# Self-attention with plain transposes and late row factors, and a last norm in token halves

### What does this kernel compute?

```python
def banded_window_attention(q, k, v, radius):
...
    s = jnp.where(valid, s, NEG_BIG)
    m = jnp.max(s, axis=-1, keepdims=True)
    p = jnp.exp(s - m)
    denom = jnp.sum(p, axis=-1, keepdims=True)
    o = jnp.einsum('...nqk,...nkd->...nqd', p, vn) / denom
...
def second_block(x, mem, positions, norm_mix_g, w_in, conv_w, conv_b, rg_a_w, rg_a_b, rg_x_w, rg_x_b,
...
    for l in range(DEPTH):
        xn = rmsnorm(h, norm_mix_g[l])
        proj = xn @ w_in[l]
...
        q = rope(q.reshape(B, S, N_ATTN_HEADS, HEAD_DIM), positions)
        k = rope(k.reshape(B, S, N_ATTN_HEADS, HEAD_DIM), positions)
        v = v.reshape(B, S, N_ATTN_HEADS, HEAD_DIM)
        attn = dilated_mixture_attention(q, k, v).reshape(B, S, ATTN_WIDTH)
...
        h = h + jnp.concatenate([attn, rec], axis=-1) @ w_out[l]
...
        hid = jnp.square(jax.nn.relu(rmsnorm(h, norm_mlp_g[l]) @ w_mlp_in[l]))
        h = h + hid @ w_mlp_out[l]
    return rmsnorm(h, norm_final_g).astype(x.dtype)
```

### What does the change do?

In self-attention the row of exponentials goes through a plain transpose as soon as it is there, and `inv_diag` is gone. VectorE writes the reciprocal of each sum 64 columns wide into `inv_wide`. After every eighth item TensorE transposes `inv_wide` into bank 2 (four transposes), ScalarE copies that into `o_rows`, VectorE multiplies the value product by it (`normed_output`), and the high and low parts of the output are taken from the result. The last MLP group's down projection makes panel 7 in two halves of 256 tokens, with statistics, factors and scaling of each half by themselves, and 16 stores of half size in place of 8.

```diff
         prob_a = at("prob_a", P_BUFS // 2 * LAT, R_ADA + 8 * KB)
         prob_b = at("prob_b", P_BUFS // 2 * LAT, R_XC)
         stat = at("stat", 3 * P_BUFS, R_ADA + 16 * KB)
-        inv_diag = at("inv_diag", P_BUFS * P, R_ADA + 17 * KB)
+        inv_wide = [at(f"inv_wide{b}", LAT, R_MORE + 9728 + 2 * KB * b) for b in range(2)]
+        o_rows = [at(f"o_rows{b}", LAT, R_ADA + (17 + 2 * b) * KB) for b in range(2)]
         prob_t = [[at("prob_t00", LT * LAT, R_H + 32 * KB), at("prob_t01", LT * LAT, R_ADA)],
                   [at("prob_t10", LT * LAT, R_G + 24 * KB), at("prob_t11", LT * LAT, R_G + 32 * KB)]]
 
...
@@ -625,10 +630,12 @@
                     sp.wait_ge(lo_done, (i - 1) * RING + s + 1)
                     sp.dma_start(raw[:, s * PANEL:(s + 1) * PANEL],
                                  panels[ds(i * RING + s, 1)].rearrange("a p n -> (a p) n")).then_inc(raw_ready[s], 16)
-            for kc in range(KC):
-                sp.wait_ge(xn_ready, norms[7].xn0 + kc + 1)
-                sp.dma_start(out[0, :, kc * LAT:(kc + 1) * LAT], x_lat[:, kc * LAT:(kc + 1) * LAT]).then_inc(out_done, 16)
-            sp.wait_ge(out_done, 16 * KC)
+            for h in range(2):
+                for kc in range(KC):
+                    sp.wait_ge(xn_ready, norms[7].xn0 + h * KC + kc + 1)
+                    sl = slice(kc * LAT + h * TH, kc * LAT + (h + 1) * TH)
+                    sp.dma_start(out[0, :, sl], x_lat[:, sl]).then_inc(out_done, 16)
+            sp.wait_ge(out_done, 16 * 2 * KC)
 
 
         @block.gpsimd
@@ -998,6 +1005,16 @@
                     if o >= 2:
                         follow(o - 2)
                 follow(KC - 2)
+                if m.n == 7:
+                    act.wait_ge(sum_done, 7 * (KC - 1) + KC - 3)
+                    for h in range(2):
+                        act.wait_ge(half_evac, h + 1)
+                        x = x_lat[:, (KC - 1) * LAT + h * TH:(KC - 1) * LAT + (h + 1) * TH]
+                        act.activation(squares[(KC - 1) % 2][:, h * TH:(h + 1) * TH], x, ACT.Square).then_inc(half_sq, 1)
+                        act.wait_ge(half_stats, h + 1)
+                        act.activation(rms[:, 2 * h:2 * h + 2], apart_means()[:, 2 * h:2 * h + 2], ACT.Sqrt, bias=eps_t)\
+                            .then_inc(half_root, 1)
+                    return
                 follow(KC - 1)
 
             def head_out(j):
...
@@ -1343,10 +1360,21 @@
                 act.activation(dst[:, 0:kt, it * P:(it + 1) * P], bank(2 + m % 2, kt * P).rearrange("p (j i) -> p j i", j=kt),
                                ACT.Copy).then_inc(a_copied, 1)
 
+            def factor_rows(c):
+
+                act.wait_ge(inv_spread, c + 1)
+                if c >= 2:
+                    act.wait_ge(mix_ready, SELF["s0"] + c - 1)
+                act.activation(o_rows[c % 2][:, :], bank(2), ACT.Copy).then_inc(inv_copied, 1)
+
             def merged(A, c):
 
-                act.wait_ge(a_values, 2 * c + 2 if A is SELF else A["h0"] + c + 1)
-                act.activation(outputs_of(A)[0][:, c * LAT:(c + 1) * LAT], bank(4 + c % 2), ACT.Copy).then_inc(ohi_done, 1)
+                if A is SELF:
+                    act.wait_ge(o_normed, c + 1)
+                else:
+                    act.wait_ge(a_values, A["h0"] + c + 1)
+                src = o_rows[c % 2][:, :] if A is SELF else bank(4 + c % 2)
+                act.activation(outputs_of(A)[0][:, c * LAT:(c + 1) * LAT], src, ACT.Copy).then_inc(ohi_done, 1)
 
             def self_attention():
 
...
@@ -1861,10 +1890,40 @@
                             add_squares(norms[(3, 7)[G["layer"] - 1]], o)
                     if G["layer"] == 1:
                         mix_parts(KC - 1)
+                    else:
+                        last_output_and_norm()
                     return
                 with dve.Fori(0, KC // RING) as i:
                     for c in range(RING):
                         output(i * RING + c, c)
+
+            def last_output_and_norm():
+
+                def evacuate(h):
+                    dve.wait_ge(half_done, h + 1)
+                    x = x_lat[:, (KC - 1) * LAT + h * TH:(KC - 1) * LAT + (h + 1) * TH]
+                    dve.tensor_tensor(x, bank((6, 4)[h], TH), x, ALU.add).then_inc(half_evac, 1)
+
+                def factor(h):
+                    dve.wait_ge(half_root, h + 1)
+                    dve.reciprocal(rms[:, 2 * h:2 * h + 2], rms[:, 2 * h:2 * h + 2]).then_inc(half_inv, 1)
+
+                def scaled(h, k0, k1):
+                    dve.wait_ge(half_rows, h + 1)
+                    for kc in range(k0, k1):
+                        if kc == KC - 1:
+                            dve.wait_ge(half_evac, h + 1)
+                        x = x_lat[:, kc * LAT + h * TH:kc * LAT + (h + 1) * TH]
+                        dve.scalar_tensor_tensor(x, x, norms[7].A[0](kc), bank(2 * h, TH), ALU.mult, ALU.mult).then_inc(xn_ready, 1)
+
+                evacuate(0)
+                factor(0)
+                scaled(0, 0, 2)
+                evacuate(1)
+                scaled(0, 2, 7)
+                factor(1)
+                scaled(0, 7, KC)
+                scaled(1, 0, KC)
 
             def log_sigmoids():
 
@@ -2240,19 +2299,31 @@
                         row = prob_row(N - 1, A["keys"])
                         total, inv = stat[:, P_BUFS + sl:P_BUFS + sl + 1], stat[:, 2 * P_BUFS + sl:2 * P_BUFS + sl + 1]
                         dve.wait_ge(a_exp, N)
-                        link(dve.reciprocal(inv, total))
                         if A is SELF:
-                            dve.tensor_scalar(inv_diag[:, sl * P:(sl + 1) * P], ident[:, :], inv, None, ALU.mult).then_inc(a_prob, 1)
+                            c, i = divmod(n - 1, 8)
+                            if i == 0 and c >= 2:
+                                dve.wait_ge(inv_spread, c - 1)
+                            dve.reciprocal(inv_wide[c % 2][:, i * 64:(i + 1) * 64], total.broadcast_to([P, 64])).then_inc(a_prob, 1)
                         else:
+                            link(dve.reciprocal(inv, total))
                             dve.tensor_scalar(row, row, inv, None, ALU.mult).then_inc(a_prob, 1)
                     if A is SELF:
                         between_items(n)
+                    if A is SELF and n % 8 == 0 and n in (16, 24):
+                        normed_output(n // 8 - 2)
                     if A is SELF and n % 8 == 6 and n >= 16:
                         low_output(A, n // 8 - 2)
                     if A is CROSS and n == 14:
                         low_output(A, 0)
                 for c in range(2 if A is SELF else 1, HEADS):
+                    if A is SELF:
+                        normed_output(c)
                     low_output(A, c)
+
+            def normed_output(c):
+                dve.wait_ge(a_values, 2 * c + 2)
+                dve.wait_ge(inv_copied, c + 1)
+                dve.tensor_tensor(o_rows[c % 2][:, :], bank(4 + c % 2), o_rows[c % 2][:, :], ALU.mult).then_inc(o_normed, 1)
 
             def low_output(A, c):
                 if A is SELF and c == 0:
...
@@ -2260,7 +2331,8 @@
                 dve.wait_ge(ohi_done, A["s0"] + c + 1)
                 sl = slice(c * LAT, (c + 1) * LAT)
                 hi, lo = outputs_of(A)
-                dve.tensor_tensor(lo[:, sl], bank(4 + c % 2), hi[:, sl].bitcast(f32), ALU.subtract).then_inc(mix_ready, 1)
+                src = o_rows[c % 2][:, :] if A is SELF else bank(4 + c % 2)
+                dve.tensor_tensor(lo[:, sl], src, hi[:, sl].bitcast(f32), ALU.subtract).then_inc(mix_ready, 1)
 
             def rg_convolution(c):
                 dve.wait_ge(win2_evac, c + 1)
...
@@ -2661,7 +2732,50 @@
                     for s in range(RING):
                         panel(i, s)
 
+            def last_down(G):
+
+                f_end = G["f0"] + G["g"] + 2
+
+                def half(h, k0, k1):
+                    return panel_product(3, (6, 4)[h], g_hi, g_lo, [(0, h * TH, TH)], n_k=G["g"], at_=hidden_at, k0=k0, k1=k1)
+
+                def stats(h):
+                    pe.wait_ge(sum_done, 7 * (KC - 1) + KC - 2)
+                    for t in (2 * h, 2 * h + 1):
+                        pe.matmul(bank(2 * t + 1, 1), act_a[:, t * P:(t + 1) * P], ones_k[:, 0:1], start=True, stop=False)
+                    pe.wait_ge(half_sq, h + 1)
+                    for t in (2 * h, 2 * h + 1):
+                        ins = pe.matmul(bank(2 * t + 1, 1), squares[(KC - 1) % 2][:, t * P:(t + 1) * P], ones_k[:, 0:1], start=False, stop=True)
+                    ins.then_inc(half_stats, 1)
+
+                def rows(h):
+                    pe.wait_ge(half_inv, h + 1)
+                    for t in (2 * h, 2 * h + 1):
+                        ins = spread(bank(2 * h, P, t % 2 * P), t)
+                    ins.then_inc(half_rows, 1)
+
+                for o in range(KC):
+                    c = o % RING
+                    pe.wait_ge(up_evac, f_end - (1 if c < 2 else 0))
```

(50 more changed lines are left out.)

### What does the profiler show before the change?

The page is one execution under the profiler, slowest core; times in us unless marked ns, Lnnn a source line. Parts: engine busy times, 40 slices in busy tenths (PEclk is TensorE's granted clock), DMA queues, the critical chain, the costliest instruction groups (busy, mean ns, idle before and its releaser), DMA issues.

```text
span 1992.4 us, 26587 instructions
## 1 busy us (share of the span) xinstructions
PE 1955.5 (98%) x9702; PEld 1652.6 (83%) x9702; DVE 992.9 (50%) x1535; ACT 829.4 (42%) x1283; POOL 904.5 (45%) x658
## 2 busy tenths in 40 slices
PE   8999999999999999889999999999999999999998
PEld 7999999999988885557888888877867878888886
DVE  5879877657456304884313112368864562112123
ACT  6325243434355235563422224457565453232231
POOL 1357565656424331553454454655722345453542
PEclk9999999999999999989999999999999999999999
DMA  8234343433312121002232332332211123232321
GB/s 352 89 110 172 125 149 119 156 131 124 116 64 74 63 64 42 22 22 90 85 102 88 105 105 85 107 136 85 95 64 43 64 85 106 77 113 85 106 85 63
DMA packets 53345, 197.71 MB, mean 99 GB/s; under 512 B 6048, under 2 KB 6656, under 8 KB 51456
## 3 DMA queue, kind: packets, MB, share of 16 engines
q1 hardware_dynamic: 52096, 191.47, 27.7%
q10 hardware_dynamic: 1152, 4.92, 0.7%
HBM read 194.27 MB, written 2.10 MB: 99 GB/s over the span
## 4 chain that ended last, share of the span: by engine, by line
PE 90%; DVE 5%; ACT 1%; DMA 1%; issue 1%; POOL 0%; SPq 0%; DVEq 0%; ACTq 0%
PE ps L2375 49%; PE ps L2557 13%; PE ps L2594 8%; PE ps L2389 3%; PE ps L2364 2%; PE ps L2363 2%; PE ps L2362 2%; PE ps L2966 1%; PE ps L2786 1%; PE ps L2777 1%; PE ps L2856 1%; DVE ada_prod L1490 1%; PE ps L2953 1%; PE ps L2984 1%; PE ps L3116 1%
## 5 line engine op out<-in xcount | busy, mean ns | idle before, releaser
L664 POOL TENSOR_TENSOR wlo<-raw,whi 128x512 fp32r<-128x512 f32 x488 | 669.5, 1399 | 876.1 <-ACT whi L718 847.6
L718 ACT ACTIVATE whi<-raw 128x1024 fp32r<-128x1024 f32 x244 | 253.6, 1053 | 264.8 <-PE ps L2375 175.7
L2375 PE MATMUL ps<-h_hi,whi 128*128 128x512 f32 (+2 forms) x952 | 351.1, 384 | 0.0
L2375 PE MATMUL ps<-h_hi,wlo 128*128 128x512 f32 (+2 forms) x952 | 347.5, 380 | 0.0
L2375 PE MATMUL ps<-h_lo,whi 128*128 128x512 f32 (+2 forms) x952 | 346.9, 379 | 0.0
L672 POOL TENSOR_TENSOR wlo<-raw,whi 128x512 fp32r<-128x512 f32 x108 | 160.6, 1501 | 122.1 <-ACT whi L896 121.7
L2375 PEld LDWEIGHTS ps<-h_hi,whi 128*128 128x128 f32 x952 | 175.1, 188 | 34.6 <-issue 1.9
L2375 PEld LDWEIGHTS ps<-h_lo,whi 128*128 128x128 f32 x952 | 174.7, 188 | 34.2 <-issue 1.9
L2375 PEld LDWEIGHTS ps<-h_hi,wlo 128*128 128x128 f32 x952 | 174.8, 188 | 32.4
L2375 PE MATMUL ps<-g_hi,whi 128*128 128x512 f32 x432 | 168.0, 389 | 0.0
L2375 PE MATMUL ps<-g_lo,whi 128*128 128x512 f32 x432 | 168.0, 389 | 0.0
(11 more groups left out here) (496 smaller groups left out, 3736.4 us busy)
## 6 DMA issues: line engine op xcount, KB each, us to landing
raw<-panels SPq DMA_DIRECT2D x280, 512.0 KB, 3.3
ada_w<-ada_t SPq DMA_DIRECT2D x56, 512.0 KB, 3.9
ada_f<-ada_p SPq DMA_DIRECT2D x8, 1024.0 KB, 19.5
x_lat<-x_t SPq DMA_DIRECT2D x2, 1024.0 KB, 7.1
out<-x_lat SPq DMA_DIRECT2D x8, 256.0 KB, 2.2
x_ctx<-ctx_t SPq DMA_DIRECT2D x2, 512.0 KB, 8.2
cond_b<-cond SPq DMA_DIRECT2D x1, 1024.0 KB, 27.3
x_ctx<-mem_t ACTq DMA_DIRECT2D x1, 1024.0 KB, 4.7
```

The costliest lines, as they stand in the source:

```text
L664: ins = pool.tensor_tensor(wlo[:, sl], raw[:, sl], whi[:, sl].bitcast(f32), ALU.subtract)
L718: act.activation(whi[:, sl], raw[:, sl], ACT.Copy).then_inc(hi_done, 1)
L2375: ins = pe.matmul(bank(banks + b, n), wt[:, w], a[:, at_(kc, c0):at_(kc, c0) + n], start=kc == k_start and j == 0, stop=kc == n_k - 1 and ...
```

### What were the times without the change?

| what | value |
|---|---|
| time, median of 3 runs | 1992.84 us (1992.39 to 1995.32) |
| the profiled execution: own time, span | 1994.19 us, 1992.4 us |
| busy over the span | PE 98%, PEld 83%, DVE 50%, ACT 42%, POOL 45% |
| 1445.0 to 1529.6 us (self-attention with what is laced into it), 84.6 us | PE 82.16 us, DVE 45.52, ACT 52.48, POOL 12.51; clock 1.00 |
| 1980.6 to 1992.4 us (after the last product), 11.8 us | PE 2.79 us, DVE 6.23, ACT 0.89; clock 0.66 |

### What was predicted before the run?

The prediction took TensorE, 97% busy, to bound self-attention. It summed 7.5 us from that stage and 1.5 us from the last norm to 9 us saved: 1984 us, range 1979 to 1990.

### Did it help?

About level: a run takes 0.25% more time than it did.

The changed kernel took 1997.62 us (median of 19 runs, 1995.7 to 2001.09) against 1991.85 us for the kernel before beside it (1989.74 to 1996.69). The ratio is 1.0025, 95% interval 1.0019 to 1.0031: slower by about 5 us, where 9 us less had been forecast.

A forecast was written before the change was run, and what follows sets the result against it.

The forecast's parts named there:

- A plain transpose frees about 0.6 us of TensorE time per row: Self-attention, TensorE: a row of four plain transposes needs about 0.5 us, where products with the diagonal took 1.08 us.
- The stage gives back 7.5 us, since plain groups take 5.3 us: Self-attention: groups without value products or memory keys fall from 6.3 to 5.3 us; the stage gives back about 7.5 us.
- That wait: Self-attention: at each spread TensorE waits for the copy of the row before last; no size given.
- VectorE loses a 0.29 us product per row and has room: Self-attention, VectorE: a product of 0.29 us per row goes away, so VectorE has room.
- The clock falls when the stream is thinned: 2005 us, and a chance of 0.05 to be slower: Self-attention: waits bring TensorE to 1.2 GHz; half the stage so costs over 20 us, time 2005 us; chance of slower 0.05.
- The last norm in halves saves 1.5 us: Kernel's end: the last scaled chunk ends near 1988.2 instead of 1989.76, 1.5 us saved.
- 16 us less matmul work: Self-attention, TensorE: some 18 us less work over 32 rows, the four spreads add 2 us; not all 16 come out.

### Why was the prediction wrong?

**The main cause is TensorE's clock in self-attention.** In the changed kernel the granted clock fell three times from 1.00 to 0.5, and equal work took 6.6 us longer. With thirteen unused matmuls in TensorE's longest waits, and nothing else changed, the clock stayed at 1.00, self-attention fell from 90.3 to 83.6 us, and the kernel's ratio to the kernel before from 1.0025 to 0.9988. The attention part alone gave 1.0022, the last norm alone 0.9992. That is why the kernel got slower; that it would not have been 9 us faster at full clock either has other causes, told below.

What the prediction said, step by step:

- *A plain transpose frees about 0.6 us of TensorE time per row.* Right. Two transposed rows take 1.09 us, where two products with the diagonal took about 2.2.
- *The stage gives back 7.5 us, since plain groups take 5.3 us.* Wrong, and the first of the two steps that failed. At full clock the stage took 83.6 us against 83.9: 0.3 us. In the prediction's own terms, 0.5 us had been forecast ahead of the first value product, 1.5 us between the first two and 5.5 us net behind them; measured were 1.0 us lost, 0.5 us lost and 1.8 us gained. Of the three groups of four rows without value product or memory keys, all put at 5.3 us, two hold a spread (the four transposes of the row factors behind every eighth row); they took 8.1 and 7.2 us, where the old ones had taken 6.2 and 6.1. The third took 5.8 us for 6.3. In these traces TensorE works in order: at the spread it stands until ScalarE has copied the row before last (at the third spread, until VectorE has written the last reciprocal), and the next scores stand behind it. With the spread moved behind the second score row of the next group, TensorE reached the next scores 5.1 us sooner over three groups, and 1.9 us came back in the groups behind them. That wait had been named, but no size was put on it.
- *VectorE loses a 0.29 us product per row and has room.* Wrong in size. A reciprocal written 64 columns wide took 0.55 us, against 0.16 + 0.33 us for the narrow reciprocal and the product with the identity that it replaced: 17.6 us in all for 15.6. The four products that now normalise the outputs, 0.68 us each, come on top. Reciprocals one column wide took back 0.18% of the time, some 3.6 us. At full clock they made the way to the first three spreads and the first value product 2.3 us shorter, and the twice as many transposes that they need in the spreads took back 1.7 us of it. The wait for a copy ahead of the first spread fell with them from 1.94 to 0.71 us, but not for this reason alone: with wide reciprocals it was 0.99 us in an execution in which one VectorE operation did not meet GpSimd (see the last section).
- *The clock falls when the stream is thinned: 2005 us, and a chance of 0.05 to be slower.* The mechanism was named and held for unlikely, which is the second step that failed. It was priced too high as well: the clock rose again each time, so that it was low for some 17 us in all and not for half the stage, and the falls cost 6.6 us, not over 20.
- *The last norm in halves saves 1.5 us.* Right in kind, 0.9 us in size. The last scaled chunk came 13.4 us after the residual of panel 6 began, where it had been 14.5; the two transposes of the second half's factors took 0.69 us at a low clock (0.65 in the 2.1 us around them), where those of the first half took 0.38, and the last of 16 stores landed 2.9 us after the last chunk, where the last of 8 had taken 2.6.

The Trainium skill, in "TensorE: Matmul & The Clock Gate", section "A second HAM failure mode: psum-queue depth-cycling", tells of a kernel in which short idle times between groups of matmuls, while PSUM banks are cycled, make the clock swing between half and full rate. This case's trace agrees: two banks take the rows in turn, the waits are 0.3 to 1.9 us each, and the clock is 0.50 or 1.00.

### What carries over to other kernels?

Where one engine is 97% busy, count what paces the loop once that engine is faster, in order of issue, before the saving is booked; here 16 us less matmul work, by the forecast's count, gave 0.3 us at full clock. Then look at the waits that are new: an engine stream that was saturated had been keeping its own clock up, and a cut that leaves holes in it can cost more than it frees. A small transfer of data between engines (here the spread) belongs behind work that is ready, not in front of it; that was worth some 3 us of the stage in the trace, though the measured times with and without the move, 0.05% apart, hardly show it.

### What did the runs show of the hardware that was not expected?

- With the same order of work up to the third group, the clock stayed at 1.00 in one execution (with unused matmuls in the waits of later rows) and fell to 0.78 and 0.80 over two stretches of 4 us in another (with the later spread). Whether a thin stretch is followed by a fall differs from execution to execution.
- VectorE's reciprocal costs time by its columns: 158 ns for one, 162 to 181 for four, 253 for 16, 549 for 64, so about 6.2 ns for each further column, where a tensor-tensor operation of 512 columns took 690 ns, 1.3 ns a column. The line of the kernel after:

```profile
L2306 DVE RECIPROCAL inv_wide<-stat 128x64 f32<-128x64 f32 x32 | 17.6, 549 | 12.6 <-ACT prob_b L1351 10.1 <-ACT prob_a L1351 2.4
```

The Trainium skill, in "VectorE: DVE Perf Modes", section "First, the fixed hardware budget", says that the reciprocal is an iterative divide with a repeat count of 8. The measured 6.2 ns a column against 1.3 agree with a cost of several passes per element.

- A VectorE operation took over twice its time while GpSimd worked. In the kernel after, a tensor-tensor operation of 512 columns took 1.58 us from 1461.08, with two GpSimd operations running from 1459.62 to 1462.12; the next of its kind, from 1463.66, took 0.62 us (timeline):

```profile
1459.62 2.50 POOL L671 TENSOR_TENSOR wlo<-raw,whi 128x512 fp32r<-128x512 f32 x2 [12.07 <-ACT whi L725]
1461.08 1.58 DVE L2369 TENSOR_TENSOR o_lo<-ru,o_hi 128x512 fp32r<-128x512 f32 x1
```

It stands ahead of the row that made TensorE wait 1.94 us, and is about 0.95 us of that wait: with the attention part alone GpSimd's operations came earlier against it, it took 0.63 us, and the wait was 0.99 us. The kernel with the later spread had it at 0.63 us too, which is where the 0.8 us ahead of its row 7 come from. That the meeting with GpSimd is the cause is argued from when the two ran; no experiment moved one of them alone.
